# Gate and up products of a float32 transformer kernel: the turned rows' high and low halves as one 512-column operand, summed on VectorE

**Profiler page.** How to read it: one execution, slowest core, us unless ns; L and a number is a source line. 1 busy time by engine, 2 the same in 40 slices (tenths; PEclk the granted TensorE clock), 3 DMA queues, 4 the chain that set the end, 5 groups by cost and what they waited for, 6 DMA issues and landing times.

```text
span 1702.6 us, 24305 instructions
## 1 busy us (share of the span) xinstructions
PE 1644.1 (97%) x10586; PEld 1487.0 (87%) x10586; DVE 957.6 (56%) x1052; ACT 773.1 (45%) x944; POOL 44.9 (3%) x119
## 2 busy tenths in 40 slices
PE   7999998999999999999999999998999999999998
PEld 7899897689999999987899998987999877889986
DVE  5545555445445555468655444576555667765556
ACT  5443444444434543456644344434444445544442
POOL 1000000100000000001000000000000001000000
PEclk9999998899999999999999999999999999999999
DMA  7555555026555465533356554446656442366552
GB/s 236 198 198 174 173 165 195 1 97 213 186 187 187 149 217 178 195 95 109 125 189 208 184 187 144 129 149 190 214 181 201 165 162 101 113 222 198 185 192 74
DMA packets 187864, 283.57 MB, mean 167 GB/s; under 512 B 5687, under 2 KB 142510, under 8 KB 187630
## 3 DMA queue, kind: packets, MB, share of 16 engines
q1 hardware_dynamic: 184702, 271.29, 48.3%
q0 software_dynamic: 3056, 10.73, 2.0%
HBM read 280.46 MB, written 1.05 MB: 165 GB/s over the span
## 4 chain that ended last, share of the span: by engine, by line
PE 85%; DVE 8%; ACT 3%; DMA 2%; issue 1%; SPq 0%; POOL 0%; DVEq 0%; ACTq 0%
PE wk L564 13%; PE wk L565 13%; PE wk L566 13%; PE acc L564 13%; PE acc L565 13%; PE acc L566 13%; DVE weights_low L1526 3%; ACT weights_high L1176 1%; DMA weights_raw<-mlp_w_up_dram 1%; PE wk L802 1%; DMA weights_raw<-ffn_w_in_dram 1%; PE wk L794 1%; DVE x_rows L1980 0%; PE wk L589 0%; PE acc L814 0%
## 5 line engine op out<-in xcount | busy, mean ns | idle before, releaser
L1526 DVE TENSOR_TENSOR weights_low<-weights_raw,weights_high 128x2048 fp32r<-128x2048 f32 (+1 forms) x258 | 586.1, 2275 | 515.8 <-ACT weights_high L1176 515.7
L1176 ACT ACTIVATE weights_high<-weights_raw 128x2048 fp32r<-128x2048 f32 (+1 forms) x258 | 489.3, 1899 | 244.0 <-PE acc L566 78.8
L564 PE MATMUL wk<-turned_high,weights_high 128*128 128x256 f32 x1936 | 549.3, 284 | 0.6 <-DVE weights_low L1526 0.6
L565 PE MATMUL wk<-turned_low,weights_high 128*128 128x256 f32 x1936 | 548.7, 283 | 0.0
L566 PE MATMUL wk<-turned_high,weights_low 128*128 128x256 f32 x1936 | 548.7, 283 | 0.0
L564 PEld LDWEIGHTS wk<-turned_high,weights_high 128*128 128x128 f32 x1936 | 372.3, 192 | 3.8 <-issue 1.3
L565 PEld LDWEIGHTS wk<-turned_low,weights_high 128*128 128x128 f32 x1936 | 372.3, 192 | 2.5
L566 PEld LDWEIGHTS wk<-turned_high,weights_low 128*128 128x128 f32 x1936 | 372.3, 192 | 0.0
L564 PE MATMUL acc<-weights_high,hidden_high 128*128 128x512 f32 x616 | 241.8, 393 | 7.2 <-DVE hidden_low L1648 7.2
L565 PE MATMUL acc<-weights_low,hidden_high 128*128 128x512 f32 x616 | 241.1, 391 | 0.0
L566 PE MATMUL acc<-weights_high,hidden_low 128*128 128x512 f32 x616 | 240.3, 390 | 0.0
(11 more groups left out here) (290 smaller groups left out, 1116.6 us busy)
## 6 DMA issues: line engine op xcount, KB each, us to landing
weights_raw<-ffn_w_in_dram SPq DMA_DIRECT2D x88, 1024.0 KB, 5.1
weights_raw<-ffn_w_out_dram SPq DMA_DIRECT2D x44, 1024.0 KB, 4.8
weights_raw<-mlp_w_up_dram SPq DMA_DIRECT2D x32, 1024.0 KB, 5.5
weights_raw<-mlp_w_down_dram SPq DMA_DIRECT2D x32, 1024.0 KB, 4.9
weights_raw<-sb_w_in_dram SPq DMA_DIRECT2D x12, 1024.0 KB, 5.1
weights_raw<-a_w_in_dram SPq DMA_DIRECT2D x12, 1024.0 KB, 5.2
weights_raw<-ple_w_gate_dram SPq DMA_DIRECT2D x8, 1024.0 KB, 5.0
weights_raw<-sb_w_out_dram SPq DMA_DIRECT2D x4, 1024.0 KB, 5.1
```

Of the source, the lines that this page charges most:

```text
L564: nc.tensor.matmul(dst, lh, rh, start=first, stop=False)
L565: nc.tensor.matmul(dst, lh, rl, start=False, stop=False)
L1176: A(part(whi, u), part(raw, u), ACT.Copy).then_inc(high_ready, 1)
L1526: V.tensor_tensor(part(wlo, u), part(raw, u), part(whi, u).bitcast(F32), ALU.subtract).then_inc(unit_ready, 1)
```

**Starting point.**

- time, median of 3 runs: 1708.21 us (1708.05 to 1710.14)
- profiled execution: its own time, its span: 1704.36 us, 1702.6 us
- mean granted TensorE clock: 0.986
- TensorE matmul busy: 1644.1 us, 97% of the span, 10,586 matmuls
- VectorE busy: 56% of the span
- ScalarE busy: 773.1 us, 45%
- DMA: 283.57 MB, mean 167 GB/s
- matmuls into `wk` of L564, L565, L566: 1,936 each, mean 284, 283, 283 ns
- matmuls into `acc` with the hidden rows: 616 each, mean 393, 391, 390 ns

**Task.**

```python
D_MODEL, SEQ, D_FF, D_FF_2 = 1024, 256, 2816, 4096

def swiglu(x, w_in, w_out):                 # ffn, four times
    gate, up = jnp.split(x @ w_in, 2, axis=-1)
    return (jax.nn.silu(gate) * up) @ w_out

def squared_relu_mlp(x, w_up, w_down):      # mlp, twice
    return jnp.square(jax.nn.relu(x @ w_up)) @ w_down

# first_block:   x = x + 0.5 * rms_norm(swiglu(rms_norm(x, g[0]), w_in, w_out), g[1])
# second_block:  x = layer_norm(ALPHA * x + squared_relu_mlp(x, w_up, w_down), g, b)
```

**Patch.**

`xTh` and `xTl` become the two halves of one buffer. For all gate and up groups but the opening and the last one, `joined_half` multiplies weight-high by both halves in one matmul of 512 columns that fills a whole PSUM bank (high product in the left 256 columns, low product in the right ones), and weight-low by `xTh` in one of 256 columns into the left ones. A group so takes two banks, one for each half of its 256 hidden columns: gate has banks 0 and 1, up has 2 and 3, in every round (in an mlp stage the groups alternate between the two pairs). VectorE adds left and right (`add_halves`); ScalarE's activation reads the sum in SBUF and stands behind a split of weights. TensorE waits until a pair's last contents have been used. The turned hidden rows of the opening go to other banks.

```diff
-        xTh = sb("turned_high", [P, KD, S], F32R)
-        xTl = sb("turned_low", [P, KD, S], F32R)
+        xT = sb("turned_halves", [P, 2, KD, S], F32R)
+        xTh, xTl = xT[:, 0], xT[:, 1]
...
+        def turned_hidden(groups, j):
+            return acc[:, 0, BANK:D] if groups == 1 else wk[:, 2 + j, :]
+        def joined(b):
+            return wk[:, b:b + 2, :].rearrange("p h (c s) -> p h s c", c=2)
...
+            def joined_half(u, h, bank):
+                wh, wl = slot(whi, u, 8), slot(wlo, u, 8)
+                c = slice(h * P, (h + 1) * P)
+                both = wk[:, bank + h, :]
+                for k in range(KD):
+                    first, last = k == 0, k == KD - 1
+                    if last:
+                        nc.tensor.matmul(both[:, 0:S], wl[:, k, c], xTh[:, k, :], start=False, stop=False, skip_group_check=True)
+                    mm = nc.tensor.matmul(both.rearrange("p (c s) -> p c s", c=2), wh[:, k, c], xT[:, :, k, :], start=first,
+                                          stop=last, skip_group_check=True)
+                    if not last:
+                        nc.tensor.matmul(both[:, 0:S], wl[:, k, c], xTh[:, k, :], start=False, stop=False, skip_group_check=True)
+                return mm
...
             def ffn(U, H, turn_second, between):
...
-                group_up(U + 2, 2)
+                group_joined(U + 2, 0)
                 pe.wait_ge(hidden_made, H + 1)
-                turn_hidden(0, lambda k, t: hid[:, 0, t * GW + k * P:t * GW + (k + 1) * P])
-                group_up(U + 3, 3)
+                turn_hidden(turned_hidden(1, 0), lambda k, t: hid[:, 0, t * GW + k * P:t * GW + (k + 1) * P])
+                group_joined(U + 3, 2)
                 down(0)
                 for r in range(2, FG):
                     gate, up, _ = ffn_units(U, r)
-                    group_up(gate, 2 * (r % 2))
-                    group_up(up, 2 * (r % 2) + 1)
+                    pe.wait_ge(act_ready, H + r)
+                    group_joined(gate, 0)
+                    pe.wait_ge(hidden_made, H + r)
                     if r < FG - 1:
+                        group_joined(up, 2)
                         down(r - 1)
+                    else:
+                        group_up(up, 2)
...
             def mlp(U, H, turn_second, n):
...
                 for r in range(2, MG):
-                    if r > 2:
-                        group_up(mlp_up_unit(U, r), r % 3)
+                    if r == 3:
+                        pe.wait_ge(hidden_ready, H + 2)
+                    if r > 3:
+                        pe.wait_ge(hidden_made, H + r - 1)
+                    if r == MG - 1:
+                        group_up(mlp_up_unit(U, r), 2)
+                    elif r > 2:
+                        group_joined(mlp_up_unit(U, r), 2 * (r % 2))
...
             # ScalarE
-            def hidden_step(h, back, bank, buffer, func, unit, splits, last):
+            def hidden_step(h, back, bank, source, buffer, func, unit, splits, sums):
                 act.wait_ge(unit_done, unit + 1)
+                if sums:
+                    split(splits[0])
                 if h - back + 1 > 0:
                     act.wait_ge(hidden_ready, h - back + 1)
-                A(hid[:, buffer, :], wk[:, bank, :], func).then_inc(act_ready, 1)
-                split(splits[0])
+                if sums:
+                    act.wait_ge(summed, sums)
+                    A(hid[:, buffer, :], source, func).then_inc(act_ready, 1)
+                else:
+                    A(hid[:, buffer, :], wk[:, bank, :], func).then_inc(act_ready, 1)
+                    split(splits[0])
+                if len(splits) == 3:
+                    split(splits[1])
                 act.wait_ge(hidden_made, h + 1)
                 A(hTh[:, buffer].rearrange("p k s -> p (k s)"), hid[:, buffer, :], ACT.Copy).then_inc(hidden_high, 1)
-                for u in splits[1:]:
-                    split(u)
+                split(splits[-1])
...
             # VectorE, ffn
-                    hidden_step(H + r, 2 * (r % 2) + 1, r % 2, up, range(gate + 4, gate + (6 if r == FG - 1 else 7)))
+                    dve.wait_ge(unit_done, gate + 1)
+                    add_halves(hid[:, r % 2, :], 0).then_inc(summed, 1)
+                    split(gate + 4)
+                    dve.wait_ge(unit_done, up + 1)
+                    if r < FG - 1:
+                        chain.link(add_halves(whole, 2))
+                        keep_hidden(H + r, r % 2, whole)
+                        split(gate + 5)
+                        low_hidden(H + r, r % 2)
+                        split(gate + 6)
...
             # VectorE, mlp
+                    dve.wait_ge(unit_done, up + 1)
+                    if r < MG - 1:
+                        add_halves(whole, 2 * (r % 2)).then_inc(summed, 1)
+                        split(up + 4)
+                        keep_hidden(H + r, r % 3, whole)
+                    else:
+                        keep_hidden(H + r, r % 3, wk[:, 2, :])
+                        split(up + 4)
+                    low_hidden(H + r, r % 3)
+                    split(up + 5)
```

More of the change, by code:

```diff
@@ L167, in build @@
         act_ready = sem("activation_ready")
+        summed = sem("first_product_summed")
         hidden_turned = sem("hidden_turned")
@@ L312, in build @@
         ple_s = {n: sem("ple_" + n) for n in ("turned", "high", "kept", "biased", "gate", "projected", "times")}
+        whole = work[:, 12288:12800]
         ple_rows = work[:, 12800:13312].rearrange("p (t n) -> p t n", t=T)
@@ L618, in group_up, with group_joined @@
                 half_up(u, 1, bank).then_inc(unit_done, 1)
+            def joined_half(u, h, bank):
[11 more added lines that the diff above has]
+                return mm
+            def group_joined(u, bank):
+                wait_unit(u)
+                joined_half(u, 0, bank)
+                joined_half(u, 1, bank).then_inc(unit_done, 1)
             def group_rows(u, t, col):
@@ L641, in open_rows, with turn_hidden @@
                             mm.then_inc(unit_done, 1)
-            def turn_hidden(bank, rows):
+            def turn_hidden(dst, rows):
                 for k in range(2):
                     for t in range(T):
-                        mm = nc.tensor.transpose(wk[:, bank, k * S + t * P:k * S + (t + 1) * P], rows(k, t), ident[:, :])
+                        mm = nc.tensor.transpose(dst[:, k * S + t * P:k * S + (t + 1) * P], rows(k, t), ident[:, :])
                 mm.then_inc(hidden_turned, 1)
@@ L760, in mlp @@
                 wait_unit(U + 2)
-                half_up(U + 2, 0, 2)
+                joined_half(U + 2, 0, 0)
                 pe.wait_ge(hidden_made, H + 2)
                 for r in range(2):
-                    turn_hidden(r, lambda k, t: hid[:, t, r * GW + k * P:r * GW + (k + 1) * P])
-                half_up(U + 2, 1, 2).then_inc(unit_done, 1)
+                    turn_hidden(turned_hidden(2, r), lambda k, t: hid[:, t, r * GW + k * P:r * GW + (k + 1) * P])
+                joined_half(U + 2, 1, 0).then_inc(unit_done, 1)
                 for r in range(2, MG):
-                    if r > 2:
-                        group_up(mlp_up_unit(U, r), r % 3)
+                    if r == 3:
[6 more added lines that the diff above has]
+                        group_joined(mlp_up_unit(U, r), 2 * (r % 2))
                     pe.wait_ge(hidden_ready, H + r - 1)
@@ L771, in mlp @@
                 pe.wait_ge(p_loaded, 16 * (n + 1))
+                pe.wait_ge(hidden_made, H + MG - 1)
                 for k in range(2):
                     for t in range(T):
-                        mm = nc.tensor.transpose(wk[:, 3, k * S + t * P:k * S + (t + 1) * P],
+                        mm = nc.tensor.transpose(wk[:, 0, k * S + t * P:k * S + (t + 1) * P],
                                                  ple_rows[:, t, k * P:(k + 1) * P], ident[:, :])
@@ L1168, in _ @@
             A = nc.scalar.activation
-            next_unit, sums = [0], [0]
+            next_unit, sums, first_sums = [0], [0], [0]
             def split(u):
@@ L1293, in open_hidden @@
                     act.wait_ge(hidden_turned, F + j + 1)
-                    A(hTh[:, j].rearrange("p k s -> p (k s)"), wk[:, j, :], ACT.Copy).then_inc(hidden_high, 1)
+                    A(hTh[:, j].rearrange("p k s -> p (k s)"), turned_hidden(r, j), ACT.Copy).then_inc(hidden_high, 1)
                 if r == 2:
@@ L1301, in ffn @@
                     gate = ffn_units(U, r)[0]
-                    last = r == FG - 1
-                    hidden_step(H + r, 2, 2 * (r % 2), r % 2, ACT.Silu, gate,
-                                range(gate + 4, gate + (6 if last else 7)), last)
+                    first_sums[0] += 1
+                    hidden_step(H + r, 2, 0, hid[:, r % 2, :], r % 2, ACT.Silu, gate, range(gate + 4, gate + (6 if r == FG - 1 else 7)),
+                                first_sums[0])
                 next_unit[0] = U + 3 * FG + 2
```

(36 more changed lines are left out.)

**Outcome.** The kernel now needs 1.2% less time.

| | before | after |
|---|---|---|
| time, median | 1708.83 us (1708.05 to 1710.14, 4 runs) | 1688.69 us (1686.77 to 1689.45, 4 runs) |
| profiled execution: its own time, its span | 1704.36 us, 1702.6 us | 1688.44 us, 1686.7 us |
| mean granted TensorE clock | 0.986 | 0.990 |
| matmuls | 10,586 | 8,954 |

The ratio is 0.988 (95% interval 0.9863 to 0.9897): 20.1 us less. The two profiled executions are only 15.9 us apart in span, since that of the kernel before is shorter than its median.

What follows compares the result with a forecast made beforehand. The prediction took TensorE to bound the kernel: 1,632 steps x 12.5 ns = 20.4 us saved, less a microsecond or so in the openings, gave 1,708.2 - 19.2 = 1,689 us, range 1,684 to 1,700 us.

Steps and rivals of the forecast that it cites:

- TensorE sets the time of the touched stages: Whole kernel: TensorE has 85% of the span in the chain of waits, 39% in the three products the change acts on.
- a matmul carries a cost beside its columns: Feed-forward rounds: each matmul carries about 12.5 ns that do not depend on its columns.
- The size of that cost: Joined gate and up steps: 12.5 ns saved in each of 1,632 steps, 20.4 us in all.
- the predicted 347.5: Joined gate and up step: 0.2275 + 0.12 = 0.3475 us for two matmuls, from 0.36 us for three.
- 1,689 us: Whole kernel: the forecast time, 1,708.2 - 19.2 us, with 0.85 chance of faster by over 0.2%.
- the additions are free: VectorE in the rounds: 102 additions of 1.2 us, 122 us in all, with no new wait expected.
- The rival: Additions ahead of VectorE's splits: 1.2 us per round shows as TensorE waiting, 79 us, about 1,768 us; chance of slower 0.08.
- the openings of the stages, where TensorE waits for loads and hidden rows, swallow about a microsecond: Stage openings: waits for loads and hidden rows swallow a microsecond or so of the gain.

**Why the time came out as predicted, and where the sum was wrong.**

**What the change did.** The main cause of the gain is one matmul fewer in 1,632 accumulation steps: a step of the gate and up product fell from 359.8 to 352.3 ns, which is 12.2 us in all. With the joining alone undone, and the new banks, waits and additions left in, the kernel took 1706.15 us beside 1704.77 us of the kernel before (ratio 1.0009, 0.9993 to 1.0026), so nothing else of the change gave or cost time that these runs can tell from nothing, up to 4.4 us slower at the end of the interval.

**That TensorE sets the time of the touched stages, and that a matmul carries a cost beside its columns: right.** In an ffn stage at the full clock 192.9 us became 190.3 in three traces of kernels with the wide matmul next to the narrow one. Rows of one width have the cost beside the columns: two matmuls of 256 columns take 2 x 120 ns and one of 512 takes 227, which is 13 ns less.

**The size of that cost: wrong, and this is the step that failed.** The prediction took 227.5 and 120 ns from rows in which all matmuls have one width and set 12.5 ns for each of 1,632 steps, 20.4 us. By turns with a narrow one, a wide matmul took 235 ns and the narrow one behind it 117, so the step lost 7.5 ns and the sum is 12.2 us. The split of the operand into two runs is not the cause: with both halves side by side the step stayed at 352.3 ns. The change of width from one matmul to the next is, for 4.0 of the 4.8 ns above the predicted 347.5: with eight wide ones first and eight narrow ones after them the step took 348.3 ns. What in the engine makes a change of width cost more was not found.

The Trainium skill ("TensorE: Matmul & The Clock Gate", section "Back-to-back issue gap") gives N / 2.4 + 2.5 ns (N columns) for the start to start distance of an isolated matmul, and says that a stream of pairs of weight load and matmul, which this kernel is, keeps another distance, about 131 ns at 512 columns. By the formula the joining would save 2.5 ns a step, an estimate of 4 us in all. The trace agrees with neither for these operands: 120 and 227 ns at 256 and 512 columns are 13 and 14 ns above N / 2.4, and 7.5 ns a step were saved.

**Then why was 1,689 us right?** By luck: an expected gain too large by 8 us was met by time from elsewhere. Of the 15.9 us between the two profiled spans, 6.6 came from stages in which no step was joined (stick-breaking 153.3 to 150.8 us, mLSTM 118.7 to 117.0, windowed attention 102.3 to 99.9), each with a higher granted clock, while the first ffn and the first mlp stage gave nothing in this pair. In a second set of runs the gain was 16.0 us by the medians (1704.77 to 1688.79 us), and 13.4 us once the difference in mean granted clock, 0.0013 at 1.75 us for each 0.001, is taken off, which is the 12.2 us of the steps within a microsecond or so. Two pairs of traces with about the same time at the lower clock (46.3 and 44.4 us, 32.8 and 32.3 us) are 12.7 and 14.5 us apart in span. Where the one or two microseconds above the steps' sum come from is open; a part lies in the second mlp stage, which took 186.9, 186.8 and 186.3 us in the traces without the joining and 184.2, 185.0 and 184.1 with it, more than the 1.6 us of its 208 steps. The other 4 us of the 20.1 are the first set's runs of the kernel before, at 1708.8 us where later sets gave 1704.8 and 1704.3; the clocks of those runs are not on record, so it is likely, and not shown, that this too is the clock.

**That the additions are free: right.** One took 1.22 us (1.2 expected), VectorE rose to 1,080.6 us (about 1,080 expected), and no joined matmul stood idle before it. The rival, one addition per round showing on TensorE and 1,768 us, did not come: VectorE had waited 516 us before its splits, of which 306 are left.

**That the openings of the stages, where TensorE waits for loads and hidden rows, swallow about a microsecond: not borne out.** The first ffn stage took 202.1 us before and 202.0 after in the first pair of traces, but there TensorE waited 2.0 us in the opening, ahead of any joined group, for the low part of a unit of weights, and no other trace has more than 0.3 us there. In two traces without the lower clock in this stage it fell from 201.4 to 199.1 us, the full 2.3 us of its 304 steps, and the first mlp stage from 190.0 to 188.5 us, where 208 steps make 1.6.

**What to carry to other kernels.**

Where TensorE runs without gaps, fewer and wider matmuls for the same columns can pay, here 7.5 ns for each one saved, and idle time of another engine can pay the price: 123 us more work on VectorE cost nothing that could be measured. Read a matmul's cost from rows in which it has the neighbours that it will have, since a wide one beside narrow ones took 235 ns and not 227, and keep one width in a row where the order is free. With gains of about 1%, compare runs at equal granted clock before a difference is put down to the change, and look whether stages that the change does not touch moved as well. Before a stage is said to have gained nothing, look at a second pair of traces: here the gain of the first ffn stage was hidden by one wait of 2.0 us in its opening.

**What the runs showed of the hardware.**

In rows of one width alone, distances from start to start at the full clock were 120 ns at 256 columns and 227 at 512. Taken by turns they were 117 and 235. With eight of each width in a row, the first wide one after narrow ones took 233 and the first narrow one after wide ones 113.

Most stretches at the lower clock follow one in which TensorE was partly or nearly idle. Windows of before in the stick-breaking stage, columns as above:

```profile
285.00:288.00 3.00, 0.31 (x5) 0.93 0.50 174
288.00:291.00 3.00, 0.62 (x2) 0.50 0.72 232
```

TensorE was busy for 0.31 us of 3, then the granted clock fell to half (1.2 GHz) and stayed there for 20.5 us, with TensorE busy again for most of them.

In the mLSTM stage the clock fell with no idle time ahead of it. Windows of before:

```profile
1063.00:1066.00 3.00, 3.00 (x28) 0.97 0.61 211
1066.00:1069.00 3.00, 3.00 (x15) 0.50 0.02 5
```

By the trace TensorE had a matmul under way all the time, matmuls of 8 columns every 0.11 us since 1061.8 us, and at 1065.8 us the clock fell for 6.8 us. All seven traces have such a fall in this stage. So the lower clock does not come behind idle time alone.

The stick-breaking stage's low stretch was 13.7 us in three traces and 17.1 in three others, and a whole run of one kernel ranged from 1701.67 to 1711.48 us with mean clocks of 0.989 down to 0.984. The Trainium skill ("TensorE: Matmul & The Clock Gate", section "What's actually happening") says that the window over which the gate watches activity is free-running and does not start anew with the kernel; the scatter between runs of the same kernel agrees with that, and no run here shows it by itself.
